# Attention stages: the head sums leave GpSimd and ScalarE for VectorE, and the reciprocals are spread by a selector product

## What was changed

`psO` is summed by VectorE, one operation for each key/value head: ScalarE still copies one half to the other half's partitions (`tmp`), and VectorE adds the other half straight from PSUM. ScalarE's second copy and GpSimd's addition are gone. The widening on GpSimd is gone too: TensorE transposes the 128x8 reciprocals to 8x128 behind step 4 (step 1 without a window), which takes a `psT` turn of its own (`TU` is `U + 2`); VectorE's `pick` multiplies them with a 0/1 table into `dR` (8x512, each head in its own column block), and at step 8 one float32 product with a second 0/1 table (`gsel`, 8x128) takes the place of the four transposes. The two tables come in by two small transfers at the start of each stage.

```diff
--- before.py
+++ after.py
@@ -691,7 +691,7 @@
 
 
-def attention(nc, name, N, q_d, kc_d, vc_d, sink_d, gate_d, out_d, k_d=None, v_d=None, mask_d=None):
+def attention(nc, name, N, q_d, kc_d, vc_d, sink_d, gate_d, out_d, pick_d, k_d=None, v_d=None, mask_d=None):
 
     NB = N // P
     win = k_d is not None
@@ -699,7 +699,7 @@
     NT = NW + 2
     NK = NT * P
     U = 2 * NT
-    TU = U + 1
+    TU = U + 2
     SL, LAG = max(NH, U), 2
     STEPS = NB * SL + LAG + 2
     WK = N + 2 * P if win else 0
@@ -718,7 +718,7 @@
         tmp, sm = s.sb("tmp", [P, 2, 4 * P]), s.sb("sm", [P, 2, 4 * P])
         mk = s.sb("mk", [P, 3 if win else 1, NK])
         ident, nsink = s.sb("ident", [P, P]), s.sb("nsink", [P, 2, NH])
-        wide, widened = s.sb("wide", [P, 2, NH, HD]), s.sem("widened")
+        sel, gsel, dR = s.sb("sel", [NH, 4]), s.sb("gsel", [NH, P]), s.sb("dR", [NH, 4 * P])
         nm, den, sx, rden = (s.sb(n, [P, 2, NH]) for n in ("nm", "den", "sx", "rden"))
         psS, psT, psO = s.ps("S", [P, 2, 2 * CH]), s.ps("T", [P, 2, CH]), s.ps("O", [P, 2, CH])
         k_in, q_in, g_in, stored = s.sems("k_in", len(cuts)), s.sems("q_in", 2), s.sems("g_in", 2), s.sems("stored", 2)
@@ -730,15 +730,15 @@
             s.sem(x) for x in ("turned", "led", "freed", "summed", "crossed", "added", "gated", "signed"))
         block = s.block()
 
-        SPREAD_AT = 8 if win else 3
-        free = (4, SPREAD_AT) if win else ()
+        TURN_AT, SPREAD_AT = (4, 8) if win else (1, 3)
+        free = (TURN_AT, SPREAD_AT) if win else ()
         scoring = [u for u in range(SL) if u not in free]
 
         def place(u):
 
-            return u + (u > SPREAD_AT)
-
-        SPREAD = SPREAD_AT + 1
+            return u + (u > TURN_AT) + (u > SPREAD_AT)
+
+        RDEN, SPREAD = TURN_AT + 1, SPREAD_AT + 2
 
         def head(u):
 
@@ -777,6 +777,8 @@
             if win:
                 sp.dma_start(mk[:], mask_d).then_inc(mask_in, 16)
             sp.dma_start(nsink[:, 0], sink_d).then_inc(const_in, 16)
+            sp.dma_start(sel[:], pick_d[:, 0:4]).then_inc(const_in, 16)
+            sp.dma_start(gsel[:], pick_d[:, 4:4 + P]).then_inc(const_in, 16)
             queries(1)
             if win:
                 sp.dma_start(vf[:, 0:VW], v_d.rearrange("t p d -> p t d")).then_inc(v_in, 16)
@@ -798,40 +800,28 @@
 
             def rest(b, half):
                 pool.wait_ge(qled, 2 * b + half + 1)
-                wait(pool, widened, b - 1)
                 part = slice(half * GQ, (half + 1) * GQ)
                 pool.tensor_tensor(qs[HD:P, b % 2, part], qf[HD:P, b % 2, part], qs[HD:P, b % 2, part].bitcast(F32), ALU.subtract).then_inc(qparted, 1)
 
             def gate(b):
-                pool.wait_ge(crossed, 4 * b + 4)
+                pool.wait_ge(added, 2 * b + 2)
                 pool.wait_ge(freed, (b + 1) * TU)
                 wait(pool, stored[b % 2], b // 2 * 16)
                 pool.wait_ge(qparted, 2 * min(b + 3, NB))
-                pool.tensor_tensor(sm[:, b % 2], sm[:, b % 2], tmp[:, b % 2], ALU.add).then_inc(added, 1)
-                pool.wait_ge(added, b + 1)
                 pool.tensor_tensor(ob[:, b % 2], sm[:, b % 2], gR[:, b % 2], ALU.mult).then_inc(gated, 1)
                 pool.wait_ge(gated, b + 1)
                 pool.dma_start(out_d[:, :, b * P:(b + 1) * P].rearrange("j p t -> p j t"),
                                ob[:, b % 2].rearrange("p (j t) -> p j t", t=P)).then_inc(stored[b % 2], 16)
 
-            def widen(b):
-                pool.wait_ge(inverted, b + 1)
-                pool.wait_ge(qparted, 2 * min(b + 2, NB))
-                wait(pool, turned, (b - 2) * TU + SPREAD + 1)
-                pool.tensor_copy(wide[:, b % 2], bcast(rden[:, b % 2], HD, 2)).then_inc(widened, 1)
-
             pool.wait_ge(const, 2)
             for b in range(2):
                 for half in range(2):
                     rest(b, half)
-            widen(0)
             for b in range(NB):
                 if b + 2 < NB:
                     for half in range(2):
                         rest(b + 2, half)
                 gate(b)
-                if b + 1 < NB:
-                    widen(b + 1)
             for q in range(2):
                 pool.wait_ge(stored[q], 16 * (NB // 2))
 
@@ -868,19 +858,23 @@
                 kt, g, r = u // 2, u % 2, (b * U + u) % 4
                 pe.wait_ge(freed, b * TU + place(u) + 1)
                 if kt == 0:
-                    wait(pe, crossed, 2 * (2 * (b - 1) + g + 1))
+                    wait(pe, added, 2 * (b - 1) + g + 1)
                     pe.wait_ge(vparted, 2)
                 val = vs[:, b + kt, g] if kt < NW else vs[:, VW + kt - NW, g]
                 nc.tensor.matmul(psO[:, g], val, pT[:, r, 0], start=(kt == 0), stop=False)
                 nc.tensor.matmul(psO[:, g], val, pT[:, r, 1], start=False, stop=(kt == NT - 1)).then_inc(summed, 1)
 
+            def turn_rden(b):
+                n = b * TU + RDEN
+                pe.wait_ge(inverted, b + 1)
+                pe.wait_ge(freed, n - 1)
+                nc.tensor.transpose(psT[0:NH, n % 2, 0:P], rden[:, b % 2], ident[:]).then_inc(turned, 1)
+
             def spread(b):
                 n = b * TU + SPREAD
-                pe.wait_ge(widened, b + 1)
                 pe.wait_ge(freed, n - 1)
-                for j in range(4):
-                    tr = nc.tensor.transpose(psT[:, n % 2, j * P:(j + 1) * P], wide[:, b % 2, 2 * j:2 * j + 2].rearrange("p h d -> p (h d)"), ident[:])
-                tr.then_inc(turned, 1)
+                pe.wait_ge(const_in, 48)
+                nc.tensor.matmul(psT[:, n % 2], gsel[:], dR[:], start=True, stop=True).then_inc(turned, 1)
 
             for hh in range(NH):
                 scores(0, hh)
@@ -890,6 +884,8 @@
                     scores(b + 1, head(u))
                 if u < U and b < NB:
                     turn(b, u)
+                    if u == TURN_AT:
+                        turn_rden(b)
                     if u == SPREAD_AT:
                         spread(b)
                 if valued(t):
@@ -928,11 +924,9 @@
 
             def cross(b, g):
                 act.wait_ge(summed, b * U + U - 1 + g)
-                wait(act, added, b - 1)
+                wait(act, added, 2 * (b - 2) + g + 1)
                 to, of = (slice(0, HD), slice(HD, P)) if g == 0 else (slice(HD, P), slice(0, HD))
                 nc.scalar.copy(tmp[to, b % 2], psO[of, g]).then_inc(crossed, 1)
-                wait(act, gated, b - 1)
-                nc.scalar.copy(sm[to, b % 2], psO[to, g]).then_inc(crossed, 1)
 
             for p in range(FIRST):
                 key_heads(p)
@@ -995,13 +989,18 @@
 
             def invert(b):
                 dve.wait_ge(summed_up, b + 1)
-                wait(dve, widened, b - 1)
+                wait(dve, turned, (b - 2) * TU + RDEN + 1)
                 nc.vector.reciprocal(rden[:, b % 2], den[:, b % 2]).then_inc(inverted, 1)
 
             def rest(b, u):
                 n, m = b * TU + place(u), b * U + u
                 dve.wait_ge(led, m + 1)
                 tt(pT[:, m % 4, 1], psT[:, n % 2], pT[:, m % 4, 0].bitcast(F32), ALU.subtract).then_inc(freed, 1)
+
+            def pick(b):
+                n = b * TU + RDEN
+                dve.wait_ge(turned, n + 1)
+                tt(dR[:].rearrange("h (j t) -> h j t", t=P), bcast(psT[0:NH, n % 2, 0:P], 4), bcast(sel[:], P, 2), ALU.mult).then_inc(freed, 1)
 
             def scale_gate(b):
                 n = b * TU + SPREAD
@@ -1010,7 +1009,13 @@
                 wait(dve, gated, b - 1)
                 tt(gR[:, b % 2], psT[:, n % 2], gb[:, b % 2], ALU.mult).then_inc(freed, 1)
 
-            dve.wait_ge(const_in, 16)
+            def add(b, g):
+                dve.wait_ge(crossed, 2 * b + 1 + g)
+                wait(dve, gated, b - 1)
+                rows = slice(g * HD, (g + 1) * HD)
+                tt(sm[rows, b % 2], psO[rows, g], tmp[rows, b % 2], ALU.add).then_inc(added, 1)
+
+            dve.wait_ge(const_in, 48)
             nc.vector.tensor_scalar(nsink[:, 1], nsink[:, 0], -1.0, None, ALU.mult).then_inc(signed, 1)
             if win:
                 dve.wait_ge(mask_in, 16)
@@ -1039,8 +1044,12 @@
                     invert(b)
                 if u < U and b < NB:
                     rest(b, u)
+                    if u == TURN_AT:
+                        pick(b)
                     if u == SPREAD_AT:
                         scale_gate(b)
+                if valued(t - 1) and valued(t - 1)[1] >= U - 2:
+                    add(valued(t - 1)[0], valued(t - 1)[1] - (U - 2))
                 if b + 1 < NB and u == SL - 1:
                     shift(b + 1)
 
@@ -2774,10 +2783,10 @@
                     if not full:
                         continue
                 if part:
-                    attention(nc, f"att{n}", N, q, kcT[0], vc, t["attn_sink"][l], gates[0:4], y[0:4])
```

(12 more changed lines are left out.)

## The computation

```python
def windowed_attention(q, k, v, kc, vc, sink):      # 8 heads of 64, 2 key/value heads
    ...
    s_loc = jnp.einsum('bnqhgd,bnkhd->bnhgqk', qb, kw).astype(jnp.float32) * scale
    ...
    s_loc = jnp.where(mask[None, :, None, None], s_loc, NEG_INF)
    s_ctx = jnp.einsum('bnqhgd,blhd->bnhgql', qb, kc).astype(jnp.float32) * scale
    ...
    p = jax.nn.softmax(jnp.concatenate([s_loc, s_ctx, s_sink], axis=-1), axis=-1)
    ...
    o = (jnp.einsum('bnhgqk,bnkhd->bnqhgd', p_loc, vw)
         + jnp.einsum('bnhgql,blhd->bnqhgd', p_ctx, vc))
    return o.reshape(bn, s, ATT_W)
```

## Baseline

| | |
|---|---|
| time, median of 3 (lowest to highest) | 4704.65 us (4703.47 to 4705.42) |
| the profiled execution: time, span | 4703.47 us, 4701.8 us |
| TensorE busy over the span | 3909.2 us (83%) |
| VectorE busy | 2466.3 us (52%) |
| ScalarE busy | 1651.0 us (35%) |
| GpSimd busy | 1224.7 us (26%) |
| mean granted TensorE clock | 0.925 |
| stretch 2100 to 2340 us (240 us of the second layer's attention): TensorE, VectorE, ScalarE, GpSimd busy | 202.41, 182.69, 201.00, 83.31 us |
| granted clock in that stretch | 1.00 |

### One profiled run, no edit

The page is one execution under the profiler, slowest core; times in us unless marked ns, Lnnn a source line. Parts: engine busy times, 40 slices in busy tenths (PEclk is TensorE's granted clock), DMA queues, the critical chain, the costliest instruction groups (busy, mean ns, idle before and its releaser), DMA issues. The chain is left out here.

```text
span 4701.8 us, 50851 instructions
## 1 busy us (share of the span) xinstructions
PE 3909.2 (83%) x18808; PEld 3156.2 (67%) x18808; DVE 2466.3 (52%) x3352; ACT 1651.0 (35%) x2733; POOL 1224.7 (26%) x1037
## 2 busy tenths in 40 slices
PE   4659998687786899868869799999997967776998
PEld 1548887575475788666637578878886756664776
DVE  2635943676364595357735653340000479995554
ACT  2332102687221210158813222241111755553331
POOL 1431110233010111013302111111110058884443
PEclk8879999799897999889989899999999989997999
DMA  5342112321453312242136522232111365554443
GB/s 211 119 136 76 67 76 86 95 57 49 162 195 119 117 67 81 72 107 57 50 117 233 182 81 74 73 112 103 71 67 72 128 154 146 150 136 151 172 172 110
DMA packets 315680, 529.44 MB, mean 113 GB/s; under 512 B 26806, under 2 KB 203574, under 8 KB 299512
## 3 DMA queue, kind: packets, MB, share of 16 engines
q1 hardware_dynamic: 276874, 353.84, 24.8%
q0 software_dynamic: 38592, 172.82, 9.9%
HBM read 373.57 MB, written 153.00 MB: 112 GB/s over the span
## 5 line engine op out<-in xcount | busy, mean ns | idle before, releaser
L450 PE MATMUL in_ps<-h,in_wp 128*128 128x512 f32 x6624 | 1510.2, 390 | 18.6 <-POOL in_wp L613 18.5
L450 PEld LDWEIGHTS in_ps<-h,in_wp 128*128 128x128 f32 x6624 | 1247.7, 188 | 281.1 <-POOL in_wp L613 21.3
L1661 PE MATMUL out_ps<-out_y,out_wp 128*128 128x512 f32 x3072 | 728.7, 399 | 79.4 <-ACT out_y L1541 34.7
L1661 PEld LDWEIGHTS out_ps<-out_y,out_wp 128*128 128x128 f32 x3072 | 589.2, 192 | 218.8 <-issue 66.4
L583 DVE SCALAR_TENSOR_TENSOR cy<-cu,in_cw,cy 128x2048 f32<-128x2048 f32 x120 | 314.5, 2621 | 4.3
L1594 POOL TENSOR_TENSOR out_wp<-out_w,out_wp 128x2048 fp32r<-128x2048 f32 (+1 forms) x48 | 192.7, 4015 | 440.6 <-ACT out_wp L1530 440.6
L511 ACT ACTIVATE in_ob<-in_ps 128x2048 f32<-128x2048 f32 x37 | 69.7, 1884 | 664.1 <-PE in_ps L450 664.1
L1004 DVE TENSOR_TENSOR att_pT<-att_T,att_pT 128x512 fp32r<-128x512 f32 x320 | 220.8, 690 | 138.2 <-ACT att_pT L927 136.9
L613 POOL TENSOR_TENSOR in_wp<-in_w,in_wp 128x1024 fp32r<-128x1024 f32 x75 | 201.2, 2684 | 251.5 <-ACT in_wp L461 215.7
L1923 DVE TENSOR_SCALAR hi_z<-hi_z 128x4 f32<-128x4 f32 x1 | 0.2, 172 | 462.3 <-ACT hi_z L1880 462.3
L983 DVE CUSTOM_DVE_ANT_0 att_S<-att_S,att_mk,att_nsink 128x640 f32<-128x640 f32 x256 | 226.2, 884 | 14.4 <-PE att_S L856 14.3
(11 more groups left out here) (489 smaller groups left out, 6602.9 us busy)
## 6 DMA issues: line engine op xcount, KB each, us to landing
in_w<-in_w_in SPq DMA_DIRECT2D x75, 512.0 KB, 3.7
gates<-in_ob POOLq DMA_DIRECT2D x36, 1024.0 KB, 4.2
out_w<-in_w_out SPq DMA_DIRECT2D x32, 1024.0 KB, 4.9
out_mw<-in_w_ada_rows SPq DMA_DIRECT2D x48, 512.0 KB, 3.7
att_qf<-q SPq DMA_DIRECT2D x64, 256.0 KB, 4.3
out_yr<-y SPq DMA_DIRECT2D x16, 1024.0 KB, 7.0
x<-out_x POOLq DMA_DIRECT2D x64, 256.0 KB, 3.1
out_yr<-y SPq DMA_DIRECT2D x32, 512.0 KB, 5.8
```

Of the source, the lines that this page charges most:

```text
L450: mm = nc.tensor.matmul(ps[:, q, c * W:(c + 1) * W], wp[:, q, i, k], h[:, j, k, c * W:(c + 1) * W], start=(n + k == 0), stop=(n == 2 and k ...
L1661: mm = nc.tensor.matmul(ps[:, u % NB, :W], wp[:, u % NW, a, k], y[:, c % 2, b, k], start=(i + k == 0), stop=(i == 2 and k == KY - 1))
```

## Forecast, written ahead of the run

No engine was taken as full; the order of waits decides. Sums and selection net about zero, the spreading product adds 9 us over 32 blocks, starts add 2 us, tails return 2 us: +9 us, 4713 us, range 4688 to 4726 us.

## Timing with the edit

Change in run time: +0.76%.

| | before | after |
|---|---|---|
| time, median (lowest to highest) | 4704.06 us (4695.46 to 4705.42) | 4737.37 us (4733.04 to 4744.11) |
| profiled execution: time, span | 4703.47, 4701.8 us | 4740.44, 4738.8 us |
| a steady block of the windowed stage | 18.60 us | 19.61 us |

The kernel became slower: ratio 1.0076, 95% interval 1.0058 to 1.0094, about 33 us. The steady block is the distance between the starts of VectorE's gate products (`att_gR`, the gate times the spread reciprocals) in successive blocks; in the second layer's stage its fourteen full values lie between 18.58 and 18.62 us before and between 19.60 and 19.64 us after. It is a finer instrument here than the whole time.

A forecast was written before the change was run, and what follows sets the result against it.

The forecast's parts named there:

- likeliest case: Whole kernel: slower by over 0.2%, given 0.45; within 0.2% had 0.28 and faster by over 0.2% had 0.27.
- the longer product at step 8: TensorE's spread as one float32 product: 0.4 us more than four transposes, on the path, 0.25 to 0.3 us a block.
- a term that it had put at zero: Windowed blocks up to the maximum behind the selection: ScalarE's relief against VectorE's additions and selection, net about zero.
- the moved sums: Windowed blocks: two copies fewer free ScalarE of about 1.1 us; VectorE's first addition fills the wait the missing copy leaves.
- The rival: Additions fall wholly into VectorE's idle time, ScalarE the true limit: 0.6 us a block stays, about 4693 us; faster had 0.27.
- the step that failed: VectorE's selection, priced near 0.68 us, delays the next maximum only by the gain left: about zero at that point.
- what was left of the gain: Remainder of ScalarE's 1.1 us a block after VectorE's first addition; the selection's delay of the next maximum uses it up.
- a short idle further on: Behind the spread at step 8: absorbs some of the product's 0.4 us, leaving 0.25 to 0.3 us a block.
- Starts and tails: Stage starts: two more transfers ahead of VectorE, 1 us each, 2 us; tails give back some 1 us each, 2 us.
- 18.2 us a block: The prediction's length of a block in the two windowed attention stages, 16 blocks each, before the change.

## Looking back

### Why the prediction was wrong

The prediction gave 4713 us (4688 to 4726 us) for a kernel that took 4737.37 us against 4704.06 us. It had the direction of its likeliest case right and the size wrong: about 9 us forecast, 33 us measured, outside the range. The direction came from one term alone, the longer product at step 8; the other half of the loss was a term that it had put at zero.

**Main cause.** The slowdown comes from the new route of the reciprocals, at two places of each block, and not from the moved sums. A steady block of a windowed attention stage went from 18.60 to 19.61 us. With the moved sums alone it took 18.43 us (the kernel 4690.62 us against 4697.20 us, ratio 0.9983, interval 0.9973 to 0.9992). With the float32 product added to them (and the reciprocals transposed and selected only once a stage) it took 19.02 us. The last 0.59 us come at step 4, from VectorE's selection and from the extra turn of the transpose buffer. So the account is -0.17 + 0.59 + 0.59 = +1.01 us a block; over the two stages the blocks make 32.3 of the 37.0 us between the spans of the profiled executions. As an estimate from these block times, step 4 brought (0.59 - 0.17) x 32 = 13 us where the prediction had none, and step 8 brought 0.59 x 32 = 19 us where it had 9.

**The moved sums: mechanism right, gain small.** The prediction said that VectorE's first addition would fill the wait that ScalarE's missing copy leaves, so that little of the 1.1 us taken off ScalarE would be left. It was 0.17 us a block. The rival, 0.6 us a block from VectorE's idle time, did not come about: each addition takes 0.68 us in front of the next maximum.

**Step 4: the step that failed.** The prediction put the net of the sums and the selection at zero, "what was left of the gain". Only 0.17 us was left, while the selection (0.67 us) pushed the next maximum back by 0.59 us, and ScalarE's exponential and TensorE's scores with it. The operation's price was known; wrong was the slack set against it. Also, the prediction never counted the extra turn of the transpose buffer. With two buffers in a fixed order, one more user means that the next transposes wait for the release of the tile just in front of them: they start behind step 4's remainder instead of ahead of it. With the selection cut from 512 to 8 columns (0.14 us) the block stayed at 19.61 us, held by the turn; with the turn taken away and the selection kept at 0.67 us it stayed at 19.61 us, held by the selection; with both away it was 19.02 us. In the kernel that kept the selection without the turn the release of step 4's tile also moved behind the selection, which delayed a later group of transposes by 0.13 us; the wait that grew there was the exponential's for the maximum, from 0.61 to 1.19 us. The moved release is not the cause: with the selection read from SBUF instead, no turn and the release where it was, the last full block of each stage, where the selection took 0.67 us, took 19.61 us as well.

**Step 8: path right, size wrong twice.** The prediction said that the spreading product lies on TensorE's unbroken run and would be 0.4 us longer than the four transposes, of which 0.25 to 0.3 us would stay. By the start of the next value product TensorE was held for 1.05 us in place of 0.38 us, so 0.67 us longer, and a short idle further on absorbed little of it: the block grew by 0.59 us, and with the product's operands held rounded, one instruction in place of two, it shrank by 0.63 us to 18.98 us (the kernel to 4706.45 us). The estimate compared modelled durations, 0.70 us for one instruction and 0.63 us for the four transposes, where the occupied time, the distance to the next instruction's start, was the quantity: the transposes hold the engine for 0.38 us, a rounded product of the same 512 columns for 0.43 us, the float32 one for 1.05 us. The Trainium skill, page "FP8 and Floating Point Precision", section "TensorE Precision Notes", states that true float32 takes four passes through the array. The trace shows two instructions, and 1.05 us against the 0.43 us of the rounded product, 2.4 times and not four.

**Starts and tails: about right, and a stage left out.** VectorE's first operation waits for the last of the two added transfers. The starts cost 0.8 and 2.2 us up to the first gate product, and each tail gave 0.9 us back (from the last gate product to the issue of the last store, 7.1 to 6.2 us); the prediction had 2 us for each side. It had nothing for the small context stage, which became 2.8 us longer. Its 18.2 us a block is the mean over a stage with the short last distance in it (273.8 / 15 = 18.25 us); a steady block of the kernel before is 18.60 us. No term of its sum hung on that.

What the runs leave open is why the selector route without the moved sums let TensorE's granted clock fall in some blocks, which made that kernel 4759.27 us; a block in which it did not fall took 19.79 us. The kernel with the selection read from SBUF (4776.34 us) had such falls too.

### What to carry to other kernels

Before adding an operation to a pipelined step, find out what the next engine waits for just behind it: VectorE idled 0.84 us in front of step 4's remainder, and yet an operation of 0.67 us behind it cost 0.59 us: the idle time lay ahead of the remainder, and behind it the next maximum followed at once. A new user of a rotating buffer can be a cost of its own: here 0.59 us a block, even with an operation of 0.14 us. Price a matmul by the distance to the next start, never by its modelled duration, and a plain float32 product of 512 columns at 1.05 us against 0.43 us for a rounded one.

### What the runs showed of the hardware

A VectorE operation with both inputs in SBUF is held up by a GpSimd operation that began just before it. In the kernel that reads the selection's inputs from SBUF it took 1.78 to 1.80 us in 28 of the 32 blocks, where a GpSimd subtraction of 1.28 us had begun 0.02 to 0.04 us before it, and 0.67 us in the last two blocks of each stage, where no GpSimd operation ran beside it, and in the context stage, by the same line:

```profile
L1003 DVE TENSOR_TENSOR attc_dR<-attc_rT,attc_sel x2: 668/669/670, 245.9 to 256.7; 8x512 f32<-8x512 f32 x2
...
L1003 DVE TENSOR_TENSOR att_dR<-att_rT,att_sel x32: 669/1787/1796, 884.2 to 2433.5; 8x512 f32<-8x512 f32 x32
```

With one input in PSUM it took 0.67 us although the same GpSimd operation, 1.27 us long, had begun 0.03 us earlier. The Trainium skill, page "SBUF — State Buffer", section "Who interferes with whom", says that a VectorE instruction with two SBUF inputs contends with a GpSimd instruction that reads SBUF, that the shared port pair is an exclusive lock, and that one with at most one SBUF input, outside the two-port modes, does not contend. Both runs agree with that: the held-up selection ended 0.54 us behind the GpSimd operation, the one with an input in PSUM took its usual 0.67 us.

The granted clock can fall in one version of a loop and hold in another that does nearly the same work. With the selector route alone, the sums left as in the kernel before, it was 0.91 in some stretches of 20 us and 1.00 in others, and the blocks with the fall took 1.0 to 1.2 us longer. In the kernel with the selection read from SBUF it was 0.83 in some such stretches. In the kernels before and after it was 1.00 in all twelve stretches of 20 us from 2120 to 2360 us.
